# Layer one's experts open with a gather of the first two pairs' slots; the gather of all slots moves behind their gates, in two halves

### What is the reference?

```python
def hier_moe(h, ...):
    t = h.reshape(-1, d)                                   # 256 x 1024
    g_prob = softmax(t @ w_group_router + b_group_router)
    g_w, g_idx = lax.top_k(g_prob, 1)                      # one of 4 groups
    e_prob = softmax(logits of the 8 experts of that group)
    e_w, e_idx = lax.top_k(e_prob, TOP_K)                  # 2 experts
    weights = g_w * e_w / sum(e_w)
    combine = one-hot of the experts, times weights        # 256 x 32
    a = einsum('nd,edf->nef', t, w_gate)                   # 1024 x 256 each
    b = einsum('nd,edf->nef', t, w_up)
    hid = silu(a) * b * combine[:, :, None]
    routed = einsum('nef,efd->nd', hid, w_down)            # 256 x 1024 each
    shared = (silu(t @ w_sh_gate) * (t @ w_sh_up)) @ w_sh_down
    return routed + shared
```

### What was edited?

Layer one opens as layer two does. `place` builds `fixed` for the first four experts before the packed one-hot columns; `gather_fixed` stands first on TensorE; ScalarE and VectorE put its result with the gain into `xg2` for pairs 0 and 1, so that the copies of windows for these two pairs go. The packed gather of all slots becomes `gather_rest` in two halves: pieces 0 to 3 after the gates of pair 1 and the turned weights of pair 0, pieces 4 to 7 after the turned hidden row of pair 0 and the turned weights of pair 1, ahead of the down of pair 0. The positions of the second pairs are set off by the shared frames at once (`share_slots`), not after the gather. SyncE loads the shared expert's down weights ten ring loads later. The core of the diff:

```diff
@@ GATHER_BANKS
-        GATHER_BANKS = {"m1": (6, 0, 1, 2, 3, 5, 6, 0), "m2": (0, 1, 2, 3, 0, 1, 2, 3)}
+        GATHER_BANKS = {"m1": (0, 1, 2, 3, 0, 1, 2, 3), "m2": (0, 1, 2, 3, 0, 1, 2, 3)}
@@ SyncE
+            def load_shared_down():
+
                 sp.wait_ge(ev("gathered"), KC)
                 sp.dma_start(shared_down, t["w_sh_down"][0].rearrange("(p c) n -> p c n", c=2))\
                     .then_inc(ev("shared_down_in"), 16)
...
                         load_first_homes(cfg)
                         load_shared_rest()
+                    if place == cfg["base"] + RING + 10:
+                        load_shared_down()
@@ ScalarE, first_layer
                 take_gates(0)
-                act.wait_ge(*nth("starts_shared", 1))
-                bring(1, 1, ev("xg"))
+                take_gathered(1)
+                take_gathered(3)
                 for n in range(PAIRS):
                     take_turned_hidden(n)
                     if n + 1 < PAIRS:
                         take_gates(n + 1)
+                    if n == 0:
+                        take_gathered(5)
+                        take_gathered(7)
+                        act.wait_ge(ev("placed"), 5 * TURN[tag])
+                        act.wait_ge(*nth("starts_shared", 1))
+                        act.wait_ge(ev("xgP_even"), 4 * TURN[tag])
+                        act.wait_ge(ev("xgP_odd"), 4 * TURN[tag])
...
-            if tag == "m1":
-                first_slots()
-            else:
-                for f in (2, 3, 6, 7):
-                    take_fixed(f)
+            for f in (2, 3, 6, 7):
+                take_fixed(f)
@@ VectorE, first_layer
                 build_weighted(0, 0)
-                take_weights(0, 0, bank=7, at=0)
-                for n in range(PAIRS):
+                dve.memset(xgP[:, :, SLOTS:SLOTS + CAP], 0.0).then_inc(ev("placed"), 1)
+                take_slot_weight(0)
+                dve.wait_ge(ev("scat"), 1)
+                weighted_hidden(0, 0)
+                build_weighted(1, 1)
+                for f in range(0, KC, 2):
+                    take_gathered(f)
+                dve.wait_ge(ev("gathered"), KC)
+                dve.tensor_scalar(scat_first.bitcast(F32R), ps[:, 7, 0:256].rearrange("p (t s) -> p t s", s=P), 0.0, None,
+                                  ALU.is_gt).then_inc(ev("scat"), 1)
+                dve.wait_ge(ev("scat"), 2)
+                take_weights(1, 1)
+                for n in range(1, PAIRS):
@@ TensorE, products
+                if which == 0 and n > 1:
+                    pe.wait_ge(ev("xg"), n * 2 - 2)
                 if which == 0 and n:
-                    pe.wait_ge(ev("xg"), n * 2 + 2)
                     pe.wait_ge(ev("sil"), n)
...
-                    if which == 0 and n == 0 and k % 4 == 0:
-                        pe.wait_ge(ev("xg"), 1 + k // 4)
+                    if which == 0 and n == 0:
+                        pe.wait_ge(*fixed_ev(tag, "fixed_scalar" if k % 4 > 1 else "fixed_vector", k // 4 * 2 + k % 2 + 1))
@@ TensorE, first_layer
                     products(1, n)
+                    if n + 1 < PAIRS:
+                        products(0, n + 1)
                     if n == 0:
                         turn_weights(0)
-                    if n + 1 < PAIRS:
-                        products(0, n + 1)
+                        gather_rest(range(KC // 2))
...
                     if n + 1 < PAIRS:
                         turn_weights(n + 1, bank=5, at=256)
+                    if n == 0:
+                        gather_rest(range(KC // 2, KC))
...
             else:
-                gather()
+                gather_fixed()
                 first_layer()
@@ VectorE, place
-            if tag == "m2":
+            if True:
                 chain(dve.scalar_tensor_tensor(posm, pos, 1.0, routed, ALU.add, ALU.mult))
+                if tag == "m1":
+                    share_slots(dve, chain)
...
-                split_low(dve, tag, 1)
+                for tt in range(TT) if tag == "m1" else (1,):
+                    split_low(dve, tag, tt)
@@ VectorE, new
+        def share_slots(dve, chain):
+
+            counts = ps[:, 7, 192:224].rearrange("p (f j) -> p f j", j=4)
+            added = mask1[:, :, 0:16].rearrange("p t (f j) -> p t f j", j=2)
+            chain(dve.tensor_scalar(shared_slots, counts[:, :, 0:2], float(CAP), None, ALU.min))
+            chain(dve.tensor_tensor(added, routed.rearrange("p t (f j) -> p t f j", j=4)[:, :, :, 2:4],
+                                    shared_slots.unsqueeze(1).broadcast_to([P, TT, PAIRS // 2, 2]), ALU.mult))
+            own = posm.rearrange("p t (f j) -> p t f j", j=4)[:, :, :, 2:4]
+            chain(dve.tensor_tensor(own, own, added, ALU.add))
```

More of the change, by code:

```diff
@@ L163, in two_block_kernel, with fixed_ev @@
         }
+        def fixed_ev(tag, name, n):
+            if tag == "m1":
+                return nth(name, n)
+            per = {"fixed": 2, "fixed_pe": 4, "fixed_vector": 4, "fixed_scalar": 4}[name]
+            return nth("fixed_pe_2" if name == "fixed_pe" else name, per + n)
         def ev(name):
@@ L1160, in moe_vector @@
             if tag == "m1":
-                for f in range(0, KC, 2):
-                    take_gathered(f)
-                    if f == 0:
-                        dve.memset(xgP[:, :, SLOTS:SLOTS + CAP], 0.0).then_inc(ev("placed"), 1)
                 share_frames(dve, chain)
@@ L1301, in gather_rest @@
                     else:
-                        pe.wait_ge(*nth("fixed_scalar" if f % 2 else "fixed_vector", KC // 2))
-                    for tt in range(TT):
-                        part(f, tt, xs_high, tt == 0, False)
-                        mm = part(f, tt, xs_low, False, tt == 1)
-                    mm.then_inc(ev("gathered"), 1)
-            def gather():
-                for tt in range(TT):
-                    pe.wait_ge(ev("xs_high"), TT * turn_ + tt + 1)
-                    pe.wait_ge(ev("onehot"), TT * turn_ + tt + 1)
-                    for f in range(6):
-                        if tag == "m1" and tt == 0 and f == 5:
-                            pe.wait_ge(ev("sh_sil"), TT)
-                        part(f, tt, xs_high, tt == 0, False)
-                for tt in range(TT):
-                    pe.wait_ge(ev("xs_low"), TT * turn_ + tt + 1)
-                    for f in range(6):
-                        mm = part(f, tt, xs_low, False, tt == 1)
-                        if tt:
-                            mm.then_inc(ev("gathered"), 1)
-                for f in range(6, KC):
-                    pe.wait_ge(ev("xgP_odd" if f % 2 else "xgP_even"), 4 * turn_ + 1)
+                        pe.wait_ge(*fixed_ev(tag, "fixed_scalar" if f % 2 else "fixed_vector", KC // 2))
                     for tt in range(TT):
@@ L1524, in products @@
                 for k in range(KC):
-                    if which == 0 and n == 0 and k % 4 == 0:
-                        pe.wait_ge(ev("xg"), 1 + k // 4)
+                    if which == 0 and n == 0:
+                        pe.wait_ge(*fixed_ev(tag, "fixed_scalar" if k % 4 > 1 else "fixed_vector", k // 4 * 2 + k % 2 + 1))
                     for e in range(2):
-                        slots = xgP[:, k, 0:CAP] if n == 0 and e == 0 else xg2[:, n % 2, k, CAP * e:CAP * e + CAP]
+                        slots = xg2[:, n % 2, k, CAP * e:CAP * e + CAP]
                         mm = pe.matmul(ps[CAP * e:CAP * e + CAP, 4 + which, 0:ff], slots, chunk_row(chunks[e], k),
@@ L1844, in place @@
                                          onehot[:, tt, :], ALU.is_equal, ALU.add).then_inc(ev("onehot"), 1)
-            if tag == "m1":
-                for tt in range(TT):
-                    split_low(dve, tag, tt)
-                chain(dve.scalar_tensor_tensor(posm, pos, 1.0, routed, ALU.add, ALU.mult))
             dve.tensor_reduce(r_c, ps[:, 7, 192:224], AX, ALU.max).then_inc(ev("placed"), 1)
@@ L1866, in second_pairs @@
                 return v.rearrange("p (f j) -> p f j", j=4)[:, :, 2:4]
-            counts = ps[:, 7, 192:224]
-            shared = em[:, 0, 0:16].rearrange("p (f j) -> p f j", j=2)
             added = em[:, 1, 0:16].rearrange("p (f j) -> p f j", j=2)
             starts = second_pairs(first_slot[:, 0:EXPERTS])
-            chain(dve.tensor_scalar(shared, counts.rearrange("p (f j) -> p f j", j=4)[:, :, 0:2], float(CAP), None,
-                                    ALU.min))
-            chain(dve.tensor_tensor(starts, starts, shared, ALU.subtract))
+            chain(dve.tensor_tensor(starts, starts, shared_slots, ALU.subtract))
             dve.tensor_copy(second_pairs(starts_i[:, :]), starts).then_inc(ev("starts_shared"), 1)
-            chain(dve.tensor_tensor(added, second_pairs(counts), shared, ALU.add))
+            chain(dve.tensor_tensor(added, second_pairs(ps[:, 7, 192:224]), shared_slots, ALU.add))
             chain(dve.tensor_reduce(r_pair, em[:, 1, 0:16], AX, ALU.max))
-            for tt in range(TT):
```

(3 more changed lines are left out.)

44 lines of the change are left out of this document (16 added, 28 removed).

### What did one profiled run look like?

How to read it: one execution, slowest core, us unless ns; L and a number is a source line. 1 busy time by engine, 2 the same in 40 slices (tenths; PEclk the granted TensorE clock), 3 DMA queues, 4 the chain that set the end, 5 groups by cost and what they waited for, 6 DMA issues and landing times.

```text
span 974.6 us, 11515 instructions
## 1 busy us (share of the span) xinstructions
PE 911.2 (93%) x4589; PEld 483.8 (50%) x4589; DVE 270.4 (28%) x612; ACT 207.6 (21%) x443; POOL 23.3 (2%) x60
## 2 busy tenths in 40 slices
PE   7999999999899997999999999999998888899996
PEld 5777566555565555866557353333333333333332
DVE  3356158232111214132226142222111122201213
ACT  4233253222131214023333021111001111101112
POOL 4001200000000000000000000000000000000000
PEclk9999999999999999999998999999999999999998
DMA  9950466999999999745376999999999999999994
GB/s 314 391 190 1 179 247 223 422 421 422 420 421 420 422 421 387 265 151 173 133 296 254 409 392 424 427 427 426 428 427 427 429 430 428 429 427 424 421 419 184
DMA packets 55479, 339.86 MB, mean 349 GB/s; under 512 B 10014, under 2 KB 11186, under 8 KB 26243
## 3 DMA queue, kind: packets, MB, share of 16 engines
q1 hardware_dynamic: 49264, 337.07, 85.1%
q10 hardware_dynamic: 5746, 1.91, 0.8%
q0 software_dynamic: 416, 0.16, 0.1%
HBM read 338.07 MB, written 1.05 MB: 348 GB/s over the span
## 4 chain that ended last, share of the span: by engine, by line
PE 74%; DMA 16%; DVE 6%; ACT 2%; issue 1%; SPq 0%; DVEq 0%; ACTq 0%
PE ps L1375 16%; PE ps L1439 14%; PE ps L1529 9%; DMA ring<-in_expert_w_down_dram 9%; PE ps L2576 8%; PE ps L2725 5%; PE ps L2792 4%; PE ps L1459 3%; DMA ring<-in_w_gate_dram 2%; DMA ring<-in_w_up_dram 2%; DMA ring<-in_expert_w_up_dram 2%; PE ps L2564 1%; PE ps L1413 1%; PE ps L1274 1%; PE ps L1653 1%
## 5 line engine op out<-in xcount | busy, mean ns | idle before, releaser
L1375 PE MATMUL ps<-ring,work 128*64 128x512 f32 x1000 | 223.9, 598 | 9.2 <-DMA ring<-in_expert_w_up_dram 6.5
L1375 PEld LDWEIGHTS ps<-ring,work 128*64 128x64 f32 x1000 | 75.8, 137 | 144.8 <-issue 139.7
L1439 PE MATMUL ps<-ring,work 128*64 128x512 f32 x568 | 132.7, 609 | 9.5 <-ACT work L833 4.9
L1529 PE MATMUL ps<-ring,work 128*64 128x256 f32 x992 | 110.7, 380 | 4.5 <-DMA ring<-in_w_gate_dram 2.6
L1529 PEld LDWEIGHTS ps<-ring,work 128*64 128x64 f32 x992 | 73.8, 137 | 45.3 <-issue 15.2
L2576 PE MATMUL ps<-xT,ring 128*128 128x256 f32 (+1 forms) x384 | 85.7, 381 | 0.2 <-DVE xT L2000 0.2
L1439 PEld LDWEIGHTS ps<-ring,work 128*64 128x64 f32 x568 | 41.9, 139 | 83.5 <-issue 69.8
L2576 PEld LDWEIGHTS ps<-xT,ring 128*128 128x128 f32 x384 | 72.1, 190 | 11.3 <-issue 1.2
L833 ACT ACTIVATE work<-ps 128x256 f32<-128x256 f32 (+1 forms) x31 | 15.1, 487 | 292.3 <-PE ps L1413 292.3
L1042 DVE TENSOR_TENSOR work<-work,ps 128x512 f32<-128x512 f32 x14 | 9.6, 688 | 196.3 <-PE ps L1375 196.3
L1459 PE MATMUL ps<-parts 128*128 128x512 f32 x184 | 52.7, 415 | 5.3 <-DVE parts L1079 4.8
(11 more groups left out here) (413 smaller groups left out, 832.8 us busy)
## 6 DMA issues: line engine op xcount, KB each, us to landing
ring<-in_expert_w_gate_dram SPq DMA_DIRECT2D x20, 2048.0 KB, 17.1
ring<-in_expert_w_up_dram SPq DMA_DIRECT2D x20, 2048.0 KB, 17.3
ring<-in_w_up_dram SPq DMA_DIRECT2D x32, 1024.0 KB, 16.7
ring<-in_w_down_dram SPq DMA_DIRECT2D x32, 1024.0 KB, 16.4
ring<-in_expert_w_down_dram SPq DMA_DIRECT2D x16, 2048.0 KB, 18.5
ring<-in_w_gate_dram SPq DMA_DIRECT2D x30, 1024.0 KB, 18.1
ring<-in_expert_w_gate_dram SPq DMA_DIRECT2D x23, 1024.0 KB, 11.9
ring<-in_expert_w_up_dram SPq DMA_DIRECT2D x22, 1024.0 KB, 11.2
```

Source lines behind the costliest of these rows:

```text
L1375: mm = pe.matmul(ps[CAP * e:CAP * e + CAP, 4 + which, 0:ff], slots, chunks[e][:, k, :], start=(k0 + k == 0), stop=(k0 + k == KC - 1), skip ...
L1439: mm = pe.matmul(ps[CAP * e:CAP * e + CAP, 6 + half, :], hT[:, c0 + k, CAP * e:CAP * e + CAP], columns(chunks[e], k, half), start=(c0 + k ...
L1529: mm = pe.matmul(ps[CAP * e:CAP * e + CAP, 4 + which, 0:ff], slots, chunk_row(chunks[e], k), start=(k == 0), stop=(k == KC - 1), skip_grou ...
```

### What were the times without the change?

| | us |
|---|---|
| median of 3 runs | 973.68 (973.63 to 974.27) |
| the profiled execution | 976.36 |
| its span, first to last instruction | 974.6 |
| TensorE busy | 911.2 (93%) |
| VectorE busy | 270.4 (28%) |
| ScalarE busy | 207.6 (21%) |

### What was expected?

Layer one's end was taken to stand where the full transfer queue ends, at 421 GB/s; 3.7 us earlier, 2.5 for the shared down and 4.1 idle gave about +2.8 on 973.68, so 976.5 us; 8 in 10: 973.6 to 978.6.

### What happened to the run time?

New time over old: 1.004, so close to no change.

| | us |
|---|---|
| before, 6 runs | 974.37 (973.63 to 975.16) |
| after, 6 runs | 978.37 (977.23 to 980.68) |
| ratio, 95% interval | 1.004 (1.003 to 1.005) |
| forecast | 976.5, or 2.8 above before |
| profiled execution of after | 978.24, span 976.4 |

The medians differ by 4.0 us; the interval of the ratio is worth 2.9 to 4.9. The time lies above the range that the forecast had of its own (975.3 to 978.0) and just inside the one for 8 in 10 (973.6 to 978.6). A later repeat on another occasion, beside 22 runs of before, gave 1.0037 (1.0023 to 1.005), 3.6 us; the medians of that repeat differ by 2.4 us only (977.45 against 975.04).

The account below looks back on a forecast made before the run.

Parts of the forecast that it names:

- The start of the gates and refill 1: Layer one's opening: pair 0's gates start at 153.3 us, the first pair of waiting ring loads at 157.0, 3.7 us earlier.
- Refill 4: SyncE's pair of ring loads waiting for the down of pair 0: issued at 176.0 us instead of 160.72.
- The hole: Transfer queue in layer one's opening: idle for 4.1 us, from 173.5 to 177.6 us.
- The shared down: The shared expert's down load, formerly in idle queue time, now stands in a full queue and costs its 2.49 us.
- The shift: End of layer one's queue: (176.0 - 160.72) - 5 x 2.49 = 2.8 us later.
- The test of the arithmetic: Kernel before: refill 19, the ups of pair 8, reckoned to end at 256.9 us; TensorE got it at 259.13.
- Rival 1: Layer one's opening: the queue does not fall idle and the change is faster, -1.2 us, 972.5; chance 9%.
- Rival 2: Layer one's queue: a slower queue closes the idle gap, so no change, +0.2 us, 973.9; chance 20%.
- the 421 that the prediction named as a sign of being wrong: Transfer queue behind the idle gap: a rate above 421 GB/s would show the prediction wrong.
- Rival 3: Pair 0's mask or the gather's second half waits for VectorE: 1.5 us late gives +4.3, 978.0; chance 9%.
- From there on both queues are the same and full: Transfer queue after the end of refill 6: both kernels' queues are the same and full, refill 6 leaving at about 187.5.

Follow-up runs that it names:

- before_sd_late: The kernel before with only the shared down's load moved ten ring loads later, behind refill 5; ratio to before 1.0032 (1.0021 to 1.0044).
- after_high_only: The changed kernel without the products of the tokens' low part in layer one's packed gather; ratio to before 0.9994 (0.9985 to 1.0003).
- after_again: The changed kernel measured once more, nothing else changed; ratio to before 1.0037 (1.0023 to 1.0050).
- after_seam: The changed kernel with 14 idle products of 128 columns ahead of the turned tokens behind layer one; ratio to before 1.0013 (1.0004 to 1.0022).
- before_seam: The kernel before with 14 idle products of 128 columns ahead of the turned tokens behind layer one; ratio to before 0.9986 (0.9977 to 0.9995).

### Why was the prediction right in its mechanism, and where it was too small?

- *The start of the gates and refill 1* (153.3 and 157.0 forecast): 153.40 and 157.07. TensorE waited 0.23 us there, not the 0.7 of the prediction, which changes nothing, for the copies set the start. The first copy was to begin at 152.7 and began at 152.77. The durations of layer two's own opening carried over to layer one.
- *Refill 4* (176.0): 175.74. The gather's halves and the transposes between them took 8.0 us (164.10 to 172.07), without a wait; the evictions cost nothing.
- *The hole* (4.1 us from 173.5 to 177.6): 3.9 us from 173 to 178.
- *The shared down* (2.49 us in a full queue): before_sd_late, 2.3 us in the trace and 3.1 in time.
- *The shift* (+2.8): 2.57 in the trace, 2.3 counted from layer one's start, 2.5 by the queue's bytes. It is the term that I had slightly too large. Counted from layer one's start refill 4 came 0.56 earlier than forecast: 0.26 by the trace, and 0.30 because the layer's start was put equal in both executions. With the measured issues the prediction's own sum gives (29.91 - 15.19) - 5 x 2.49 = 2.27, as the turn of the tokens does. By parts, the earlier refill 1 (11.24 us after the start against 15.19) pays for the hole of 3.9 us, and what is left is near the shared down's 2.49.
- *The test of the arithmetic* was 2.2 us off (256.9 against 259.13), nearly as much as the shift. In after the same working, 175.74 + 1.6 + 33 x 2.49 = 259.5 for refill 19, is 2.4 off (261.92): the miss is in both and drops out.
- *Rival 1* (the queue doesn't fall idle): it did, for 3.9 us. after_high_only, with most of the hole gone, comes near that case; its interval (0.9985 to 1.0003, -1.5 to +0.3 us) holds the -1.2 us of the rival, and no difference too.
- *Rival 2* (a slower queue closes the hole): the rate behind the hole is 422 GB/s. By the letter that is above the 421 that the prediction named as a sign of being wrong; it is within what before shows (418 to 426 from 172 to 178 us) and worth 0.1 us in 40. The 358 GB/s that the Trainium skill, "DMA: Bandwidth & Descriptors", Specifications, gives for one core are exceeded through 40 us on end. Under Bandwidth the same page of the Trainium skill ties that figure to both cores of a pair streaming at once, so for this kernel, on one core, it was no bound to reckon with.
- *Rival 3* (a late mask): the mask was ready 1.4 us before TensorE came for it. That the measured 978.37 lies near this rival's 978.0 is chance.

Why the time is 978.37 and not 976.5 is shown in part. First the foot: I put 2.8 us on the median of three runs, 973.68. With more runs before stands at 974.37 (6), 974.98 (22), 975.04 (22) and 974.70 (33); the same 2.8 us would have given 977.2 to 977.8. The repeat of after had 977.45. Second, the step "From there on both queues are the same and full", from which I took it that all behind layer one stays as it was. It holds for the queue. TensorE's clock behind layer one differs between the traces of before, after and after_again, but over whole executions it is no lower in the changed kernel. The excess over the queue's 2.5 us is 1.1 to 1.5 us in the two measurements without idle products and within 0.5 of nothing in the two with them. The lower bounds of the first two (2.9 and 2.2 us), and the medians of the repeat (2.4 us apart), leave it open whether there is an excess at all; what would cause it was not found.

### What carries over to other kernels?

A ring of places hides a longer opening only as far as its loads reach: list every refill up to the first at which the old and the new order agree, with the moment its place comes free and the moment the loads ahead of it end, and don't stop at the first that fits. Where a queue is full to the end of a stage, a hole at its start and a load moved into it cost their whole length at the stage's end, less what the queue started earlier, however busy the compute engine looks. And count from a step that both executions share, on a median of many runs.

### What did the runs show of the hardware beyond that?

- Behind the same wait of 4.04 us TensorE's clock stayed low for different times: in before until 384 us, in after until past 388, in after_again 0.73, 0.50 and 0.92 from 382 to 388. The Trainium skill, "TensorE: Matmul & The Clock Gate", "What's actually happening", says that the gate follows how busy the array was and names 1.2 and 2.4 GHz. The fall behind the wait, and the 1.00 with idle products in its place (after_seam, 382 to 386 us), agree with that.
- The clock also fell where TensorE had hardly any idle time. In layer two's router, kernel after_seam, it was busy 2.00 of every 2.00 us from 512 us on, with a gap of 0.15 us at 511.47 ahead of 32 products of 36 columns, and had 0.54 from 514 and 0.50 from 516 to 520:

```profile
516.00:518.00 2.00, 2.00 (x11) 2.00 (x11) 1.60 (x10) 0.64 (x2) 0.00 (x0) 0.50 1.01 422
518.00:520.00 2.00, 2.00 (x11) 2.00 (x11) 1.72 (x10) 0.20 (x1) 0.00 (x0) 0.50 1.01 426
```

  In before_seam the same place had 1.00 throughout, and in before, which runs the same instructions there, 0.50 for 6 us. Which it is varies between executions and kernels; between before and after it was worth 1.7 us (3.31 to 1.57). Why was not found.
- One execution is no measure at this size: single times of one kernel spread over 1.5 to 4 us, and the profiled execution of after_high_only was its slowest of twelve.
